# Layer 0 expert stage of a decoder trunk: the two remainders of the v blocks on VectorE, that of the u block on GpSimd

## The chip, the cores and the metric

The kernel runs on the 8 cores of one Trainium2 chip. Every core computes layer 0 in full for all 512 tokens, from its own copy of the tables, and layer 1 for its own 64 tokens. The cores exchange nothing, so the time of an execution is that of the core that ends last. Times are device microseconds of that core. A core has five engines, each with its own instruction stream: TensorE (PE in the rows), VectorE (DVE), ScalarE (ACT), GpSimd (POOL) and SyncE (SP, which here only issues DMAs).

## What is computed

The reference is a two-layer decoder trunk: a gated DeltaNet layer, then an attention layer, each followed by PEER expert layers. The stage of this document is the PEER layer of layer 0, which mixes experts out of a table of 16384 rows:

```python
hid = einsum('td,ted->te', xb, u_tab[ids])        # x . u of each chosen expert
act = gate * gelu(hid)
out = einsum('te,ted->td', act, v_tab[ids])       # sum of act * v
```

Each token chooses 128 experts. For the first three of the four token tiles (384 tokens) the kernel computes this densely: the whole table goes through TensorE in 128 blocks of 128 experts, with a gate matrix that is zero where an expert wasn't chosen. For the last tile (128 tokens) it gathers the chosen rows and works on them with VectorE.

## The kernel before, in words

Matrix products keep float32 precision by splitting: a tensor x is written as a high part (a cast to fp32r by ScalarE) and a remainder x - high, and three products are summed (high by high, high by remainder, remainder by high). Each block of u and each block of v needs one cast and one remainder of 128x1024, each block of activations one cast and one remainder of 128x384.

The hidden products of the first 64 blocks are made in an earlier stage and kept in device memory (`early`). The stage `peer_experts` (prefix `p0e`, line 2160 on) does the rest. It runs over 64 pairs; pair j holds one early block (v block 2j, whose activations come from memory) and one late block (v block 2j+1, whose hidden products are made here).

- SyncE loads, in this order for each pair: the u block of the late half (waits for the u remainder two pairs back, which frees the buffer), the early activations, the gates of block 2j and its v block, the gates of block 2j+1 and its v block. A v load waits for the v remainder three blocks back (`v_low`).
- TensorE: `mix(2j)`, `hide(j+1)`, `mix(2j+1)`. `mix` (line 2256) makes 18 matmuls of 512 columns and waits for the v remainder and the activation remainder of its block; `hide` (line 1813) makes 24 matmuls of 384 columns and waits for the u remainder (`u_low`).
- ScalarE: the casts of v (line 2281, waits for the load and for `mix` three blocks back), of u (2274) and of the activations (2286, 2290), and the Gelu of the hidden products (2297).
- VectorE: the multiplications by the gates (`weigh_early`, `weigh_late`, line 2357) and the remainders of the activations (2379, 2384). Then, for the last tile, two dot products a pair in the first 46 pairs (line 1837), the gate weights of these two (2401), and in every pair two sums `acc += weight * row` (line 1862).
- GpSimd: the remainders of u (`low_u`, 2322) and of v (`low_v`, 2326), and it issues the gathers of rows for the last tile, two u rows a pair in the first 46 pairs (line 1830, into four buffers) and two v rows in every pair (line 1854, into six buffers).

So there are two kinds of pairs: the first 46, with dot products, and the last 18, without. There are three buffers each for v, its high part and its remainder, two for u's. Each engine goes through its list in the written order, and a wait holds up all that stands behind it on that engine. All remainders are float32 `tensor_tensor` subtractions with both inputs in SBUF.

Of the kernel before, what the change touches and what calls it, by code (L numbers as in the profile page):

```python
# [10 lines left out]
ALU = mybir.AluOpType  # L11
# [1786 lines left out]
PAIRS = NKEYS // 2  # L1798
# [360 lines left out]
def peer_experts(nc, c, name, hTh, hTl, acc, x_last, ids, gate, hid_last, weight, u_tab, uT_tab, v_tab, gates, early):  # L2159
# [3 lines left out]
    VS = 3  # L2163
    RAW_U, RAW_V, RAW_G, RAW_E = 2, 3, 4, 3
    with Stage(nc, name) as s:
# [4 lines left out]
        v = [s.sb(f"v{i}", [P, D]) for i in range(RAW_V)]  # L2170
        vh = [s.sb(f"vh{i}", [P, D], F32R) for i in range(VS)]
        vl = [s.sb(f"vl{i}", [P, D], F32R) for i in range(VS)]
# [19 lines left out]
        u_high, u_low, v_high, v_low = (s.sem(n) for n in ("u_high", "u_low", "v_high", "v_low"))  # L2192
# [4 lines left out]
        f32 = lambda ap: ap.bitcast(F32)  # L2197
# [7 lines left out]
        with s.block() as block:  # L2205
# [61 lines left out]
            @block.scalar  # L2267
            def _(act):
                def split_u(j):
                    act.wait_ge(load_u[j % RAW_U], 16 * (j // RAW_U + 1))  # L2270

                    if j >= 2:
                        act.wait_ge(hid, j - 1)
                    nc.scalar.copy(rows(uTh[j % 2][:]), rows(u[j % RAW_U][:])).then_inc(u_high, 1)  # L2274

                def split_v(m):
                    act.wait_ge(load_v[m % RAW_V], 16 * (m // RAW_V + 1))

                    if m >= VS:
                        act.wait_ge(summed, m - VS + 1)  # L2280
                    nc.scalar.copy(vh[m % VS][:], v[m % RAW_V][:]).then_inc(v_high, 1)  # L2281

                def high_early(j):

                    act.wait_ge(early_gated, j + 1)
                    nc.scalar.copy(act_h[2 * j % 4][:], ge[j % RAW_E][:]).then_inc(early_high, 1)

                def high_late(j):
                    act.wait_ge(late_gated, j + 1)
                    nc.scalar.copy(act_h[(2 * j + 1) % 4][:], gel[j % 2][:]).then_inc(late_high, 1)  # L2290

                def gelu(j):

                    act.wait_ge(hid, j + 1)
                    if j >= 2:
                        act.wait_ge(late_low, j - 1)
                    nc.scalar.activation(gel[j % 2][:], hps[j % 2][:], ACT.Gelu).then_inc(gelued, 1)

                split_u(0)
                split_v(0)  # L2300
                high_early(0)
                split_v(1)
                split_u(1)
                gelu(0)
                for j in range(PAIRS):
                    split_v(2 * j + 2) if j + 1 < PAIRS else None
                    high_late(j)
                    if j + 1 < PAIRS:
                        high_early(j + 1)
                        gelu(j + 1)  # L2310
                        split_v(2 * j + 3)
                    if j + 2 < PAIRS:
                        split_u(j + 2)
                    if j < DOT_PAIRS:
                        act.wait_ge(dots.dotted, (j + 1) * PER_PAIR)
                        nc.scalar.activation(weight[:, part(j)], hid_last[:, part(j)], ACT.Gelu).then_inc(last_gelued, 1)

            @block.gpsimd
            def _(pool):
                def low_u(j):  # L2320
                    pool.wait_ge(u_high, j + 1)
                    nc.gpsimd.tensor_tensor(rows(uTl[j % 2][:]), rows(u[j % RAW_U][:]), f32(rows(uTh[j % 2][:])), ALU.subtract).then_inc(u_low, 1)  # L2322

                def low_v(m):
                    pool.wait_ge(v_high, m + 1)
                    nc.gpsimd.tensor_tensor(vl[m % VS][:], v[m % RAW_V][:], f32(vh[m % VS][:]), ALU.subtract).then_inc(v_low, 1)  # L2326

                def fetch_u(j):
                    for i in range(j * PER_PAIR, (j + 1) * PER_PAIR):
                        dots.fetch(pool, i)  # L2330

                def fetch_v(j):
                    for i in range(j * PER_PAIR, (j + 1) * PER_PAIR):
                        mixes.fetch(pool, i)

                fetch_u(0)
                fetch_v(0)
                low_u(0)
                low_v(0)
                low_v(1)  # L2340
                low_u(1)
                fetch_v(1)
                for j in range(PAIRS):
                    if j + 1 < DOT_PAIRS:
                        fetch_u(j + 1)
                    if j + 1 < PAIRS:
                        low_v(2 * j + 2)
                    if j + 2 < PAIRS:
                        fetch_v(j + 2)
                    if j + 1 < PAIRS:  # L2350
                        low_v(2 * j + 3)
                    if j + 2 < PAIRS:
                        low_u(j + 2)

            @block.vector
            def _(dve):
                mult = lambda out, g_m: nc.vector.tensor_tensor(out, out, flat(g_m), ALU.mult)  # L2357

                def weigh_early(j):
                    m = 2 * j  # L2360
                    dve.wait_ge(load_e[j % RAW_E], 16 * (j // RAW_E + 1))
                    dve.wait_ge(load_g[m % RAW_G], 16 * (m // RAW_G + 1))

                    if m >= 4:
                        dve.wait_ge(summed, m - 3)
                    mult(ge[j % RAW_E][:], g[m % RAW_G][:]).then_inc(early_gated, 1)

                def weigh_late(j):
                    m = 2 * j + 1
                    dve.wait_ge(gelued, j + 1)  # L2370
                    dve.wait_ge(load_g[m % RAW_G], 16 * (m // RAW_G + 1))
                    if m >= 4:
                        dve.wait_ge(summed, m - 3)
                    mult(gel[j % 2][:], g[m % RAW_G][:]).then_inc(late_gated, 1)

                def low_early(j):
                    dve.wait_ge(early_high, j + 1)
                    a = 2 * j % 4
                    nc.vector.tensor_tensor(act_l[a][:], ge[j % RAW_E][:], f32(act_h[a][:]), ALU.subtract).then_inc(early_low, 1)  # L2379

                def low_late(j):
                    dve.wait_ge(late_high, j + 1)
                    a = (2 * j + 1) % 4
                    nc.vector.tensor_tensor(act_l[a][:], gel[j % 2][:], f32(act_h[a][:]), ALU.subtract).then_inc(late_low, 1)

                weigh_early(0)
                low_early(0)
                for j in range(PAIRS):
                    weigh_late(j)
                    if j + 1 < PAIRS:  # L2390
                        weigh_early(j + 1)
                    low_late(j)
                    if j + 1 < PAIRS:
                        low_early(j + 1)
                    if j < DOT_PAIRS:
                        for i in range(j * PER_PAIR, (j + 1) * PER_PAIR):
                            dots.dot(dve, i)

                    if 1 <= j <= DOT_PAIRS:
                        dve.wait_ge(last_gelued, j)  # L2400
                        nc.vector.tensor_tensor(weight[:, part(j - 1)], weight[:, part(j - 1)], gate[:, part(j - 1)], ALU.mult).then_inc(last_weighed, 1)
                        dve.wait_ge(last_weighed, j)
                    for i in range(j * PER_PAIR, (j + 1) * PER_PAIR):
                        mixes.mix(dve, i)

                dve.wait_ge(summed, 2 * PAIRS)
                for t in range(DENSE_TILES):
                    for half in range(HALVES):
                        piece = acc[:, t, half * BANK:(half + 1) * BANK]
                        nc.vector.tensor_tensor(piece, piece, ops[t][half][:], ALU.add).then_inc(added, 1)  # L2410
                dve.wait_ge(added, DENSE_TILES * HALVES)
                dve.wait_ge(mixes.used, STEPS)
# [74 lines left out]
```

## Time and profile before

| | us |
|---|---|
| median of 3 timed runs | 2553.35 (2549.16 to 2553.4) |
| span of the profiled execution, slowest core (core 5) | 2551.1 |
| spans of all cores in it | 2526.0 to 2551.1 |
| busy in the span: PE, DVE, POOL, ACT | 2112.0, 1759.4, 1364.3, 751.3 |
| remainders of v on GpSimd (L2326, 128 of them) | 327.7, 2560 ns each |
| remainders of u on GpSimd (L2322, 64) | 159.1, 2486 ns each |
| early gate multiplications (L2357 p0e_ge, 64) | 217.0, 3390 ns each |

The profiled execution takes its span plus what lies around it; the span of its slowest core stands 2.2 us under the median of the timed runs. The stage runs from about 1240 to 2130 us of the span. A busy share over the whole span says little here, as the stages have different limits; what follows reads the stage's own stretches. "DMA share" is the mean busy share of a core's 16 DMA engines, PEclk the clock that TensorE was granted, as a share of full speed.

### The profile page before, as it was taken

Reading aid. Unit: us, or ns where it says so; the run is one execution under the profiler, and the core shown is the slowest. Engines: PE = TensorE matmul, PEld = TensorE weight load, DVE = VectorE, ACT = ScalarE, POOL = GpSimd, SP = SyncE. Lnnn points to the kernel's source line nnn. Section 1 sums busy time; section 2 is a strip of 40 time slices with the busy share of each in tenths; the row PEclk is TensorE's granted clock in tenths of the full one; section 3 lists DMA queues with packets and bytes.
Section 4 is the critical chain, followed back from the end, with each engine's and each line's share of the span. In section 5 each row is a group of like instructions: output and inputs, shape, how many; then the busy total and the mean of one; then the engine's idle time right before and its main releaser. Section 6 shows DMA issues by size and latency. Waiting matters only on the chain. (4 is left out here: it accounts for less than half of the span.)

```text
span 2551.1 us, 29167 instructions; the slowest of 8 cores (2526.0 to 2551.1 us)
## 1 busy us (share of the span) xinstructions
PE 2112.0 (83%) x10899; PEld 1771.6 (69%) x10899; DVE 1759.4 (69%) x2852; ACT 751.3 (29%) x1281; POOL 1364.3 (53%) x740
## 2 busy tenths in 40 slices
PE   6998788876998889666398889888989994986685
PEld 5885688875888888655377777777778884556332
DVE  3532655525896477899399999999997555337864
ACT  2223233322223333344133333333323332320100
POOL 3340100032346776776499999999997772001350
PEclk8999999988999999999699999999999997985798
DMA  4320000023235766234999999999988774428896
GB/s 117 99 83 1 2 1 1 1 83 99 70 124 178 227 199 196 82 132 149 300 311 301 304 304 299 303 299 309 295 295 267 263 255 122 154 66 280 285 337 237
DMA packets 200875, 473.89 MB, mean 186 GB/s; under 512 B 16512, under 2 KB 122464, under 8 KB 191904
## 3 DMA queue, kind: packets, MB, share of 16 engines
q1 hardware_dynamic: 144720, 231.37, 29.2%
q0 software_dynamic: 46224, 201.87, 23.3%
q10 hardware_dynamic: 9792, 38.80, 4.2%
q8 instruction: 87, 1.43, 0.2%
q14 instruction: 52, 0.43, 0.1%
HBM read 431.88 MB, written 40.11 MB: 185 GB/s over the span
## 5 line engine op out<-in xcount | busy, mean ns | idle before, releaser
L2326 POOL TENSOR_TENSOR p0e_vl<-p0e_v,p0e_vh 128x1024 fp32r<-128x1024 f32 x128 | 327.7, 2560 | 52.7 <-ACT p0e_vh L2281 50.9
L1813 PE MATMUL p0e_hps<-p0h_hTh,p0e_uTh 128*128 128x384 f32 x512 | 178.0, 348 | 106.8 <-POOL p0e_uTl L2322 106.8
L2357 DVE TENSOR_TENSOR p0e_ge<-p0e_ge,p0e_g 128x384 f32<-128x384 f32 x64 | 217.0, 3390 | 36.1 <-DMA p0e_g<-gates 36.1
L2256 PE MATMUL p0e_ops<-p0e_vh,p0e_acth 128*128 128x512 f32 x768 | 237.7, 390 | 1.4 <-DVE p0e_actl L2379 1.3
L2256 PE MATMUL p0e_ops<-p0e_vl,p0e_acth 128*128 128x512 f32 x768 | 237.1, 390 | 0.0
L2256 PE MATMUL p0e_ops<-p0e_vh,p0e_actl 128*128 128x512 f32 x768 | 237.1, 390 | 0.0
L1930 POOL TENSOR_TENSOR p0s_low<-p0s_raw,p0s_high 128x1024 fp32r<-128x1024 f32 x64 | 177.5, 2775 | 109.5 <-ACT p0s_high L2002 109.2
L1813 PE MATMUL p0s_qps<-p0h_hTh,p0s_high 128*128 128x384 f32 x512 | 181.8, 355 | 37.8 <-POOL p0s_low L1930 37.8
L1813 PEld LDWEIGHTS p0e_hps<-p0h_hTh,p0e_uTh 128*128 128x128 f32 x512 | 97.3, 190 | 127.1 <-POOL p0e_uTl L2322 126.4
L1862 DVE SCALAR_TENSOR_TENSOR trunk_h<-p0e_v_rows,p0h_weight,trunk_h 128x1024 f32<-128x1024 f32 x128 | 171.4, 1339 | 9.1 <-DVE trunk_h L1862 0.5
L1813 PE MATMUL p0s_qps<-p0h_hTl,p0s_high 128*128 128x384 f32 x512 | 176.6, 345 | 0.0
L1813 PE MATMUL p0s_qps<-p0h_hTh,p0s_low 128*128 128x384 f32 x512 | 176.3, 344 | 0.0
L1854 POOL DMA_INDIRECT p0e_v_rows<-in_v_dram,p0h_ids x128 | 160.2, 1251 | 27.1 <-issue 21.9
L1813 PE MATMUL p0e_hps<-p0h_hTl,p0e_uTh 128*128 128x384 f32 x512 | 172.7, 337 | 0.0
L1813 PE MATMUL p0e_hps<-p0h_hTh,p0e_uTl 128*128 128x384 f32 x512 | 172.7, 337 | 0.0
L2281 ACT CAST p0e_vh<-p0e_v 128x1024 fp32r<-128x1024 f32 x128 | 134.5, 1051 | 121.0 <-PE p0e_ops L2256 96.9
L2256 PEld LDWEIGHTS p0e_ops<-p0e_vl,p0e_acth 128*128 128x128 f32 x768 | 144.1, 188 | 31.1
L2256 PEld LDWEIGHTS p0e_ops<-p0e_vh,p0e_actl 128*128 128x128 f32 x768 | 144.1, 188 | 30.7
L1830 POOL DMA_INDIRECT p0e_u_rows<-in_u_dram,p0h_ids x92 | 138.9, 1509 | 48.7 <-POOLq L72 29.2
L2256 PEld LDWEIGHTS p0e_ops<-p0e_vh,p0e_acth 128*128 128x128 f32 x768 | 143.1, 188 | 27.7 <-POOL p0e_vl L2326 1.6
L2322 POOL TENSOR_TENSOR p0e_uTl<-p0e_u,p0e_uTh 128x1024 fp32r<-128x1024 f32 x64 | 159.1, 2486 | 0.5 <-ACT p0e_uTh L2274 0.5
L2124 PE MATMUL p0g_bank<-p0g_first,p0g_second 128*128 128x128 f32 x768 | 111.6, 291 | 53.9 <-POOL p0g_first L2106 46.3
(515 smaller groups left out, 5133.2 us busy)
## 6 DMA issues: line engine op xcount, KB each, us to landing
p0e_v<-in_v_dram SPq DMA_DIRECT2D x128, 512.0 KB
p0s_raw<-in_uT_dram SPq DMA_DIRECT2D x64, 512.0 KB
p0e_u<-in_uT_dram SPq DMA_DIRECT2D x64, 512.0 KB
p0e_g<-gates SPq DMA_DIRECT2D x128, 192.0 KB
gdnp_raw<-in_a_w_in_dram SPq DMA_DIRECT2D x16, 1024.0 KB
early<-p0s_gel ACTq DMA_DIRECT2D x64, 192.0 KB
p0e_ge<-early SPq DMA_DIRECT2D x64, 192.0 KB
p0s_raw<-in_peer_w_q_dram SPq DMA_DIRECT2D x8, 1024.0 KB
```

The lines of the kernel that those rows point to most:

```text
L1813: return self.nc.tensor.matmul(out, w[:, k, :], x[:, k, 0:DENSE], start=(i == 0), stop=(i == self.steps - 1))
L1830: self.nc.gpsimd.indirect_dma_start(self.rows[i % self.ring][:], None, self.u_tab, bass.IndirectOffsetOnAxis(ap=self.ids[:, at:at + 1], ax ...
L1854: self.nc.gpsimd.indirect_dma_start(self.rows[i % self.RING][:], None, self.v_tab, bass.IndirectOffsetOnAxis(ap=self.ids[:, i:i + 1], axis ...
L1862: self.nc.vector.scalar_tensor_tensor(self.acc, self.rows[i % self.RING][:], self.weight[:, i:i + 1], self.acc, ALU.mult, ALU.add).then_in ...
L1930: nc.gpsimd.tensor_tensor(uTl[n % 2], u[n % RAWS].rearrange("p (k n) -> p k n", n=P), uTh[n % 2].bitcast(F32), ALU.subtract).then_inc(u_lo ...
L2124: last = nc.tensor.matmul(bank[b][:, m, :], second[r][:, m, :], first[r][:, m, :], start=True, stop=True)
L2256: last = nc.tensor.matmul(ops[t][half][:], lhsT[m % 4][:, at], rhs[m % VS][:, half * BANK:(half + 1) * BANK], start=(m == 0 and n == 0), s ...
L2281: nc.scalar.copy(vh[m % VS][:], v[m % RAW_V][:]).then_inc(v_high, 1)
L2322: nc.gpsimd.tensor_tensor(rows(uTl[j % 2][:]), rows(u[j % RAW_U][:]), f32(rows(uTh[j % 2][:])), ALU.subtract).then_inc(u_low, 1)
L2326: nc.gpsimd.tensor_tensor(vl[m % VS][:], v[m % RAW_V][:], f32(vh[m % VS][:]), ALU.subtract).then_inc(v_low, 1)
L2357: mult = lambda out, g_m: nc.vector.tensor_tensor(out, out, flat(g_m), ALU.mult)
```

## The change

GpSimd's list loses `low_v`, which moves to VectorE with the same operands. There the remainder of v block 2j+2 stands behind `weigh_early(j+1)`, and that of block 2j+3 behind `low_early(j+1)`, in front of the dot products. On ScalarE the cast of v block 2j+3 moves ahead of the Gelu of pair j+1.

```diff
                     high_late(j)
                     if j + 1 < PAIRS:
                         high_early(j + 1)
+                        split_v(2 * j + 3)
                         gelu(j + 1)
-                        split_v(2 * j + 3)
...
-                def low_v(m):
-                    pool.wait_ge(v_high, m + 1)
-                    nc.gpsimd.tensor_tensor(vl[m % VS][:], v[m % RAW_V][:], f32(vh[m % VS][:]), ALU.subtract).then_inc(v_low, 1)
...
                 fetch_u(0)
                 fetch_v(0)
                 low_u(0)
-                low_v(0)
-                low_v(1)
                 low_u(1)
                 fetch_v(1)
                 for j in range(PAIRS):
                     if j + 1 < DOT_PAIRS:
                         fetch_u(j + 1)
-                    if j + 1 < PAIRS:
-                        low_v(2 * j + 2)
                     if j + 2 < PAIRS:
                         fetch_v(j + 2)
-                    if j + 1 < PAIRS:
-                        low_v(2 * j + 3)
-                    if j + 2 < PAIRS:
                         low_u(j + 2)
...
+                def low_v(m):
+                    dve.wait_ge(v_high, m + 1)
+                    nc.vector.tensor_tensor(vl[m % VS][:], v[m % RAW_V][:], f32(vh[m % VS][:]), ALU.subtract).then_inc(v_low, 1)
+
                 weigh_early(0)
+                low_v(0)
                 low_early(0)
+                low_v(1)
                 for j in range(PAIRS):
                     weigh_late(j)
                     if j + 1 < PAIRS:
                         weigh_early(j + 1)
+                        low_v(2 * j + 2)
                     low_late(j)
                     if j + 1 < PAIRS:
                         low_early(j + 1)
+                        low_v(2 * j + 3)
                     if j < DOT_PAIRS:
```

## Rows read from the trace of the kernel before

**Rows 1.** View of all cores: span and mean granted clock.
```profile
core 2: 2549.2 us, clock 0.919
core 5: 2551.1 us, clock 0.934
```

**Rows 2.** Core 5, busy time of each engine by stretch, named in its first line.
```profile
core 5: us, PE busy (x) PEld busy (x) DVE busy (x) ACT busy (x) POOL busy (x), PEclk, DMA share, GB/s
1300.00:1850.00 550.00, 490.02 (x2330) 420.70 (x2329) 539.71 (x429) 175.06 (x273) 515.48 (x272) 1.00 0.94 302
1950.00:2090.00 140.00, 140.00 (x681) 123.80 (x680) 81.85 (x70) 48.44 (x69) 105.21 (x57) 1.00 0.78 262
2440.00:2500.00 60.00, 43.58 (x94) 17.52 (x92) 31.44 (x65) 2.08 (x11) 25.82 (x23) 0.97 0.99 340
```

**Rows 3.** ScalarE timeline (start us, us), casts of u; first four core 5, last two core 2.
```profile
1294.02 1.06 ACT L2274 CAST p0e_uTh<-p0e_u 128x1024 fp32r<-128x1024 f32 x1
...
1889.23 1.05 ACT L2274 CAST p0e_uTh<-p0e_u 128x1024 fp32r<-128x1024 f32 x1
...
2089.76 1.05 ACT L2274 CAST p0e_uTh<-p0e_u 128x1024 fp32r<-128x1024 f32 x1
...
2102.15 1.05 ACT L2274 CAST p0e_uTh<-p0e_u 128x1024 fp32r<-128x1024 f32 x1
...
1294.64 1.05 ACT L2274 CAST p0e_uTh<-p0e_u 128x1024 fp32r<-128x1024 f32 x1
...
1882.60 1.05 ACT L2274 CAST p0e_uTh<-p0e_u 128x1024 fp32r<-128x1024 f32 x1
```

**Rows 4.** Core 5, 1300 to 1850, groups: busy us, mean ns, idle before, releaser.
```profile
L2326 POOL TENSOR_TENSOR p0e_vl<-p0e_v,p0e_vh 128x1024 fp32r<-128x1024 f32 x77 | 196.6, 2553 | 1.5
...
L1813 PE MATMUL p0e_hps<-p0h_hTh,p0e_uTh 128*128 128x384 f32 x312 | 108.4, 347 | 60.0 <-POOL p0e_uTl L2322 60.0
...
L2281 ACT CAST p0e_vh<-p0e_v 128x1024 fp32r<-128x1024 f32 x78 | 82.0, 1051 | 67.2 <-PE p0e_ops L2256 59.3 <-issue 5.4 <-DMA p0e_v<-in_v_dram 2.5
...
L2297 ACT ACTIVATE p0e_gel<-p0e_hps 128x384 f32<-128x384 f32 x39 | 19.2, 493 | 138.4 <-PE p0e_hps L1813 138.4
```

**Rows 5.** Core 5, VectorE timeline of one pair: start us, us, instruction.
```profile
1500.91 0.55 DVE L2384 TENSOR_TENSOR p0e_actl<-p0e_gel,p0e_acth 128x384 fp32r<-128x384 f32 x1
...
1502.05 1.22 DVE L1837 SCALAR_TENSOR_TENSOR p0e_u_rows<-p0e_u_rows,p0h_x_last 128x1024 f32<-128x1024 f32 x1
...
1503.19 1.22 DVE L1837 SCALAR_TENSOR_TENSOR p0e_u_rows<-p0e_u_rows,p0h_x_last 128x1024 f32<-128x1024 f32 x1
...
1504.34 2.35 DVE L2401 TENSOR_TENSOR p0h_weight<-p0h_weight,p0h_gate 128x2 f32<-128x2 f32 x1
...
1506.73 2.69 DVE L1862 SCALAR_TENSOR_TENSOR trunk_h<-p0e_v_rows,p0h_weight,trunk_h 128x1024 f32<-128x1024 f32 x2
...
1509.33 0.55 DVE L2357 TENSOR_TENSOR p0e_gel<-p0e_gel,p0e_g 128x384 f32<-128x384 f32 x1
...
1509.80 5.58 DVE L2357 TENSOR_TENSOR p0e_ge<-p0e_ge,p0e_g 128x384 f32<-128x384 f32 x1
```

**Rows 6.** Core 5, GpSimd timeline of the same pair.
```profile
1500.72 1.09 POOL L1830 DMA_INDIRECT p0e_u_rows<-in_u_dram,p0h_ids  x1 [0.16 <-issue]
...
1502.08 2.00 POOL L1830 DMA_INDIRECT p0e_u_rows<-in_u_dram,p0h_ids  x1 [0.27 <-issue]
...
1504.09 2.59 POOL L2326 TENSOR_TENSOR p0e_vl<-p0e_v,p0e_vh 128x1024 fp32r<-128x1024 f32 x1
...
1510.25 2.41 POOL L2326 TENSOR_TENSOR p0e_vl<-p0e_v,p0e_vh 128x1024 fp32r<-128x1024 f32 x1
...
1512.60 2.37 POOL L2322 TENSOR_TENSOR p0e_uTl<-p0e_u,p0e_uTh 128x1024 fp32r<-128x1024 f32 x1
```

**Rows 7.** Core 2, busy time by stretch; columns as in the first line of Rows 2.
```profile
1300.00:1420.00 120.00, 108.23 (x518) 93.08 (x517) 117.78 (x97) 38.50 (x60) 111.93 (x60) 1.00 0.96 306
1440.00:1580.00 140.00, 140.00 (x593) 123.79 (x592) 137.38 (x112) 43.76 (x69) 130.49 (x70) 0.81 0.97 304
1300.00:1850.00 550.00, 512.65 (x2352) 444.04 (x2351) 539.77 (x432) 176.77 (x275) 512.84 (x275) 0.95 0.97 305
1950.00:2090.00 140.00, 140.00 (x679) 123.58 (x678) 82.08 (x68) 47.91 (x69) 107.80 (x57) 1.00 0.89 262
```

## The prediction

> **What bounds the kernel now.** I read the view of all cores first [rows 1]. Core 5 is the slowest, with a span of 2551.1 us; its profile page is the one shown. The median of the three timed runs is 2553.35 us, so a profiled span stands about 2 us under a time, and my sums are made on spans and 2 us are added. Core 2 ends only 1.9 us earlier, which matters at the end: the time is that of whichever core is last.
>
> Then the stretches of the stage that the diff touches [rows 2]. The stage runs 64 pairs of blocks. In the first 46 VectorE also takes two dot products of the last token tile per pair, in the last 18 it doesn't. In the first stretch TensorE is busy 490 of 550 us, in the second all of 140 us: the second is bound by TensorE, the first is not. The pace is read from ScalarE's cast of u, once a pair [rows 3]: on core 5 (1889.23 - 1294.02) / 42 = 14.17 us a pair in the first part, 2102.15 - 2089.76 = 12.39 us in the second; on core 2 (1882.60 - 1294.64) / 42 = 14.00 us. TensorE's work for a pair is the same in both parts, so 12.39 us is its own pace at full clock, and the first part loses 14.17 - 12.39 = 1.78 us a pair. The groups of instructions put that idle time in one place: the hidden matmuls wait 60.0 us in 39 pairs, 1.5 us each, for GpSimd's remainder of u [rows 4].
>
> Why that remainder is late is in the timelines of VectorE and GpSimd for one pair [rows 5, 6]. A gating multiplication of 128x384 takes 0.55 us at 1509.33 and 5.58 us at 1509.80. During the long one GpSimd runs two remainders back to back, 1510.25 to 1514.97, and VectorE ends 0.4 us after the second. The multiplication of 128x2 takes 2.35 us and ends with the remainder that runs beside it. So a two-input VectorE instruction and a GpSimd remainder exclude one another here. Adding what excludes: VectorE's own steps, from start to start, are 2 x 0.5 (remainders of act; one shown) + 2 x 1.14 (dots) + 0.1 + 2.69 (both mixes) + 2 x 0.47 (gates) = 7.0 us; GpSimd's three remainders are 2.59 + 2.41 + 2.37 = 7.37 us. Together 14.4 us, and this pair lasts from 1500.91 to about 1515.3, 14.4 us. The first part is bound by this sum. The Trainium skill, SBUF — State Buffer, Who interferes with whom, says that a VectorE instruction with two SBUF inputs and a GpSimd instruction that reads SBUF take turns, the second waiting in full; the trace agrees, with 5.58 us for a 0.55 us instruction.
>
> **The change, part by part.**
> Removed: two of GpSimd's three remainders, 2 x about 2.5 us a pair (2553 ns is the mean of 77) [rows 4].
> Added: the same two on VectorE, 128x1024 each. No such instruction is in this stage on VectorE. Nearest are the dots, 128x1024 with two tensor inputs, 1.14 us from start to start; scaling the 128x384 gate (0.47 us, again start to start) at the same slope gives the same 1.14. The dearer bound is a mix, 2.69 / 2 = 1.34 us. I take 1.14: neither output depends on the instruction before, as with the dots. So 2.3 us a pair (at most 2.7), and below 2 x 0.94, twice the gate's cost, it cannot go.
> The excluding sum becomes 7.0 + 2.3 + 2.4 = 11.7 us (at most 12.1), below TensorE's 12.39: the turn-taking stops being the bound in the first part.
> Moved on ScalarE: the cast of the odd v block now stands ahead of the Gelu of the next pair. It waits for the even mix on TensorE to end, the Gelu for the hidden matmuls that follow that mix, so the cast's 1.05 us [rows 4] fits in the 4.1 us between the two (a third of 12.39: one hidden group and two mixes of 9216 columns each). Cost nothing; with the old order the cast would come 4 us later.
> New waits on VectorE: each v remainder waits for its cast, and what stands behind it waits too. Behind the odd one are dots, weights, mixes, and the next pair's gates. From the end of the even mix to the remainder of the late activation that TensorE needs next: cast 1.15, v remainder 1.14, dots 2.3, weights 0.1, mixes 2.7, GpSimd's u remainder in the way 2.4, gates 1.0, v remainder 1.14, act remainder 0.5 = 12.4 us. TensorE needs it after two hidden groups and two mixes, 16.5 us. Slack 4.1 us a pair: hidden. If the cover were gone, every us over it would cost 46 us in the first part.
> GpSimd's queue: the row gathers no longer stand behind v remainders. They cost GpSimd 1 us alone and 2.00 us beside a dot, while the dot is not lengthened (1.22 us both times) [rows 5, 6]. Four gathers of up to 2 us, one u remainder of 2.4 us and a wait of up to 1.3 us for VectorE make 11.7 us: GpSimd keeps up. Its u remainder is ready about 12.8 us after the even mix begins (the hidden group ends at 8.3, then Gelu 0.5, cast of u 1.05, a wait of 0.5 or so for VectorE, 2.4 of its own) and is needed at 16.5.
> SyncE's queue: a v load waits for the v remainder three blocks back, which now comes earlier; the load then has about 13 us until its cast. It stands ahead of the next u load, and both come earlier with it.
>
> **What is late next.** TensorE at 12.39 us, or the DMA. Read the last two columns of [rows 2, 7]. The first part moves 302 GB/s on core 5 at a DMA share of 0.94, core 2 305 at 0.97. In the gathering at the program's end the share is 0.99 on core 5, at 340 GB/s [rows 2], so a share near 1.0 is reachable and I read it as the ceiling. If a packet costs the same after the change, a pair can't take less than share times pace: 0.94 x 14.17 = 13.3 us on core 5 and 0.97 x 14.00 = 13.6 us on core 2. The bytes are 302 x 14.17 = 4.28 MB a pair; TensorE's pace would want 345 GB/s.
> Core 2 has another limit: from 1440 to 1580 its granted clock is 0.81 (a mean of the two levels 1.2 and 2.4 GHz, after 120 us at 1.00 with TensorE nine tenths busy), and TensorE is busy in all 140 us [rows 7]. TensorE is there the bound already, for about 12 pairs, and the change gives them nothing.
> So core 5 wins (14.17 - 13.3) x 46 = 40 us and comes to 2511. Core 2 wins 34 pairs x about 0.4 to 0.5 us = 14 to 17 us (13.5 to 13.6 against 14.0) and comes to 2534 at most. The last core is then core 2 or one like it: 2549 - 17 + 2 = 2534; I say 2532, as both digits of the share are rounded. Fill, tail and the last 18 pairs bring nothing: TensorE has no gap there.
>
> **The rivals.**
> A (forecast, 0.55): DMA sets the pace, 2510 to 2545.
> B (0.15): packets get cheaper when the turn-taking stops, and the first part goes at TensorE's pace or near it. For it: in the second part the share is 0.78 on core 5 at 262 GB/s, which is 336 GB/s at a share of one, against 321 in the first. Against: core 2 has 0.89 at 262, which is 294. Time: core 5 wins 1.78 x 46 = 82 us, core 2 (14.0 - 12.39) x 34 = 55 us to 74 if its clock holds: 2472 to 2510. The Trainium skill, HBM Reference, Specifications (TRN2), gives a core about 358 GB/s when both of a pair stream; 345 GB/s is under that, so by this rule B would hold; this trace shows 340 at the program's end and no more than 305 in this stage.
> C (0.18): no measurable difference, 2546 to 2558. The DMA is the bound already on core 2's kind, or the clock falls for longer as TensorE works more densely; the port's sum was then only as long as what else there was. Against: core 5's share of 0.94, and TensorE's waits fall on GpSimd, hardly on loads.
> D (0.12): slower. VectorE becomes a chain that stands still: the odd v remainder waits for its cast in front of dots and mixes, and the dots then wait for gathered rows. Its sum is 11.7 us, so it decides from 14.0 - 11.7 = 2.3 us of standing still a pair. At 3 us a pair takes 14.7, and core 5 loses 0.5 x 46 = 25 us: 2578. Against: the 4.1 us of slack, and the gathers are issued a pair ahead. For: VectorE is in order and has two new waits a pair.
> That the change doesn't do what it says has no room: both remainders leave GpSimd for all 128 blocks.
>
> **How the numbers follow.** Forecast 2532 us, likeliest case's own range 2510 to 2545. The 8 in 10 range must hold A, C and most of B: 2482 to 2556. This kernel can be told from no change at about 0.2%, 5 us: faster is A and B and a little of C, 0.72; same 0.16; slower 0.12.
>
> **What would show it.** After the change VectorE's gate should take about 0.55 us or at most some 3 (one GpSimd remainder in its way), never 5.6; the v remainder on VectorE about 1.2 us. The pace of the u cast in the first part should be 13.2 to 13.6 us with a DMA share of 0.98 or more. A pace near 12.4 with a share below 0.95 is B. A share still at 0.94 to 0.97 with a pace of 14 is C. VectorE idle ahead of the v remainder by over 2 us a pair, with TensorE waiting for VectorE, is D. The second part should stay at 12.39. I am wrong most easily in the price of a packet under full load.

## The result and the profile after

The changed kernel takes 2536.91 us (median of 21 runs, kernel before beside it 2557.28); the ratio is 0.9906, 95% interval [0.9886, 0.9925]. The medians hold some executions in which a die runs at a lower clock; the ratios and the profiles leave them out (without them this median is 2532.68 us), so that times are compared below by the ratios. The forecast was 2532 us, 21 us under the time before; 0.9% is 24 us. In the profiled execution the span of the slowest core went from 2551.1 to 2525.5 us.

View of all cores, changed kernel:

```profile
core 2: 2525.5 us, clock 0.929
core 5: 2503.6 us, clock 0.933
core 7: 2522.5 us, clock 0.928
```

Against [rows 1], core 5 wins 47.5 us and core 2, again the last, 23.7 us.

Busy time by stretch, core 5 and then core 2 (columns: length, busy PE, PEld, DVE, ACT, POOL with instruction counts, PEclk, DMA share, GB/s):

```profile
1300.00:1800.00 500.00, 469.91 (x2224) 407.54 (x2223) 422.60 (x482) 169.66 (x259) 284.44 (x185) 0.99 0.97 317
1930.00:2040.00 110.00, 110.00 (x535) 97.19 (x534) 60.78 (x72) 39.03 (x54) 47.99 (x27) 1.00 0.79 262
...
1300.00:1800.00 500.00, 473.30 (x2238) 410.27 (x2238) 424.35 (x487) 171.52 (x263) 304.05 (x186) 0.99 0.96 316
1440.00:1580.00 140.00, 131.22 (x619) 113.25 (x618) 112.47 (x131) 45.32 (x70) 81.47 (x51) 0.99 0.98 323
```

In [rows 2] VectorE and GpSimd were busy 98% and 94% of the first part; now it is 85% and 57%, TensorE rises from 89% to 94%, and the DMA from 302 to 317 GB/s. The last 18 pairs are as before, TensorE busy throughout. The pace is read from the casts of u again; first and last in the first part, core 5 (41 pairs) and core 2 (40 pairs):

```profile
1293.56 1.04 ACT L2274 CAST p0e_uTh<-p0e_u 128x1024 fp32r<-128x1024 f32 x1
...
1849.62 1.05 ACT L2274 CAST p0e_uTh<-p0e_u 128x1024 fp32r<-128x1024 f32 x1 [1.88 <-DMA p0e_u<-in_uT_dram]
...
1304.42 1.04 ACT L2274 CAST p0e_uTh<-p0e_u 128x1024 fp32r<-128x1024 f32 x1
...
1837.08 1.04 ACT L2274 CAST p0e_uTh<-p0e_u 128x1024 fp32r<-128x1024 f32 x1
```

That is 556.06 / 41 = 13.56 us on core 5 (14.17 in [rows 3]) and 532.66 / 40 = 13.32 us on core 2 (14.00). Over all eight cores, read the same way between 1290 and 1850 us, the paces were 13.95 to 14.17 us with a median of 14.00 and are now 13.30 to 13.57 with a median of 13.37: core 5 was the slowest of them before. Between 0.6 and 0.7 us times 46 pairs is 28 to 31 us; the rest of the 24 and 47 us by core is how the cores enter the stage and where they differ later, for instance core 5's first cast of u is at 1228.8 us now and was at 1239.3.

Who waits for whom shows what the bound has become. VectorE's timeline over one pair of core 2:

```profile
1514.67 1.23 DVE L2377 TENSOR_TENSOR p0e_vl<-p0e_v,p0e_vh 128x1024 fp32r<-128x1024 f32 x1 [1.67 <-issue]
1515.81 0.55 DVE L2373 TENSOR_TENSOR p0e_actl<-p0e_gel,p0e_acth 128x384 fp32r<-128x384 f32 x1
1516.28 0.55 DVE L2368 TENSOR_TENSOR p0e_actl<-p0e_ge,p0e_acth 128x384 fp32r<-128x384 f32 x1
1518.02 1.23 DVE L2377 TENSOR_TENSOR p0e_vl<-p0e_v,p0e_vh 128x1024 fp32r<-128x1024 f32 x1 [1.19 <-ACT p0e_vh L2281]
1519.16 1.22 DVE L1837 SCALAR_TENSOR_TENSOR p0e_u_rows<-p0e_u_rows,p0h_x_last 128x1024 f32<-128x1024 f32 x1
...
1520.31 1.22 DVE L1837 SCALAR_TENSOR_TENSOR p0e_u_rows<-p0e_u_rows,p0h_x_last 128x1024 f32<-128x1024 f32 x1
...
1521.45 2.35 DVE L2398 TENSOR_TENSOR p0h_weight<-p0h_weight,p0h_gate 128x2 f32<-128x2 f32 x1
1523.84 2.68 DVE L1862 SCALAR_TENSOR_TENSOR trunk_h<-p0e_v_rows,p0h_weight,trunk_h 128x1024 f32<-128x1024 f32 x2
1526.43 0.55 DVE L2346 TENSOR_TENSOR p0e_gel<-p0e_gel,p0e_g 128x384 f32<-128x384 f32 x1
1526.90 0.55 DVE L2346 TENSOR_TENSOR p0e_ge<-p0e_ge,p0e_g 128x384 f32<-128x384 f32 x1
```

The gates take 0.55 us and no more 5.58 [rows 5]. One instruction still stands beside a GpSimd remainder, the small multiplication with 2.35 us; GpSimd's u remainder runs from 1520.96 to 1523.78. The v remainders take 1.23 us, 1.14 from start to start, and the second one stands behind a wait for ScalarE. ScalarE waits in turn; waits and groups of core 2, 1300 to 1800 (engine and line, waited for: us in total, times, longest; then two groups):

```profile
ACT p0e_vh L2281 <- DMA p0e_v<-in_v_dram: 155.5, 44, 7.6
DVE p0e_vl L2377 <- ACT p0e_vh L2281: 62.3, 32, 7.3
PEld p0e_ops L2256 <- DVE p0e_vl L2377: 23.1, 13, 3.8
PE p0e_ops L2256 <- DVE p0e_actl L2373: 20.8, 15, 3.5
PE p0e_hps L1813 <- POOL p0e_uTl L2322: 4.4, 5, 1.5
```
```profile
L2322 POOL TENSOR_TENSOR p0e_uTl<-p0e_u,p0e_uTh 128x1024 fp32r<-128x1024 f32 x38 | 111.9, 2946 | 161.2 <-ACT p0e_uTh L2274 161.1
...
L2346 DVE TENSOR_TENSOR p0e_ge<-p0e_ge,p0e_g 128x384 f32<-128x384 f32 x37 | 20.4, 552 | 4.4 <-issue 4.4
```

In [rows 4] the casts of v waited 2.5 us for loads and 59.3 for TensorE. Now they wait 155.5 us for loads, VectorE's remainders wait for the casts, and TensorE for the remainders. TensorE's wait for the u remainder went from 60.0 us to 4.4. The chain starts at the DMA.

### The profile page after: what moved, and what is told of

It reads as the page before. It is cut to its first block and busy times, and to the rows that moved or that the text cites. A ratio compares the mean times of both kernels' runs of the same rounds, so it can differ in the third digit from the quotient of the medians.

```text
span 2525.5 us, 29167 instructions; the slowest of 8 cores (2499.8 to 2525.5 us)
## 1 busy us (share of the span) xinstructions
PE 2116.7 (84%) x10899; PEld 1778.9 (70%) x10899; DVE 1641.2 (65%) x2980; ACT 755.0 (30%) x1281; POOL 1051.3 (42%) x612
## 5 line engine op out<-in xcount | busy, mean ns | idle before, releaser
L2322 POOL TENSOR_TENSOR p0e_uTl<-p0e_u,p0e_uTh 128x1024 fp32r<-128x1024 f32 x64 | 178.1, 2783 | 305.6 <-ACT p0e_uTh L2274 305.6
L2256 PE MATMUL p0e_ops<-p0e_vh,p0e_acth 128*128 128x512 f32 x768 | 243.0, 398 | 36.1 <-DVE p0e_actl L2373 32.0
L2377 DVE TENSOR_TENSOR p0e_vl<-p0e_v,p0e_vh 128x1024 fp32r<-128x1024 f32 x128 | 156.6, 1224 | 176.7 <-ACT p0e_vh L2281 143.7
L1854 POOL DMA_INDIRECT p0e_v_rows<-in_v_dram,p0h_ids x128 | 167.6, 1310 | 41.9 <-issue 34.1
L1862 DVE SCALAR_TENSOR_TENSOR trunk_h<-p0e_v_rows,p0h_weight,trunk_h 128x1024 f32<-128x1024 f32 x128 | 176.7, 1380 | 9.2 <-DVE trunk_h L1862 0.5
L1837 DVE SCALAR_TENSOR_TENSOR p0e_u_rows<-p0e_u_rows,p0h_x_last 128x1024 f32<-128x1024 f32 x92 | 146.0, 1623 | 0.0
L2124 PEld LDWEIGHTS p0g_bank<-p0g_first,p0g_second 128*128 128x128 f32 x768 | 95.1, 195 | 71.0 <-POOL p0g_first L2106 58.6
L1830 POOL DMA_INDIRECT p0e_u_rows<-in_u_dram,p0h_ids x92 | 121.8, 1324 | 55.0 <-POOLq L72 29.2
```

What stands on the lines that cost most here:

```text
L1830: self.nc.gpsimd.indirect_dma_start(self.rows[i % self.ring][:], None, self.u_tab, bass.IndirectOffsetOnAxis(ap=self.ids[:, at:at + 1], ax ...
L1837: self.nc.vector.scalar_tensor_tensor(u, u, 1.0, self.x, ALU.mult, ALU.mult, accum_out=self.hid[:, at:at + 1]).then_inc(self.dotted, 1)
L1854: self.nc.gpsimd.indirect_dma_start(self.rows[i % self.RING][:], None, self.v_tab, bass.IndirectOffsetOnAxis(ap=self.ids[:, i:i + 1], axis ...
L1862: self.nc.vector.scalar_tensor_tensor(self.acc, self.rows[i % self.RING][:], self.weight[:, i:i + 1], self.acc, ALU.mult, ALU.add).then_in ...
L2124: last = nc.tensor.matmul(bank[b][:, m, :], second[r][:, m, :], first[r][:, m, :], start=True, stop=True)
L2256: last = nc.tensor.matmul(ops[t][half][:], lhsT[m % 4][:, at], rhs[m % VS][:, half * BANK:(half + 1) * BANK], start=(m == 0 and n == 0), s ...
```

## The experiments

Ratios are taken to the kernel before on the same chip; the experiments ran on several chips. A pace is that of the u casts between 1290 and 1850 us.

**e1: the cast order alone**, in the kernel before.

```diff
                         high_early(j + 1)
+                        split_v(2 * j + 3)
                         gelu(j + 1)
-                        split_v(2 * j + 3)
```

> The kernel before with one part of the change alone: ScalarE casts the odd v block ahead of the next pair's Gelu; all remainders stay on GpSimd. Theory (in the kernel before, VectorE and GpSimd take turns and their sum of 14.0 to 14.2 us sets the pair): nothing of that sum changes, so the pace of the u cast stays 14.0 to 14.2 us and the time is within 0.3% of the kernel before. Rival (the earlier cast is what helped, as TensorE gets its v block sooner): pace 13.3 to 13.6 us and some 20 us off, a ratio near 0.991.

Two times can be compared, 2560.13 and 2563.22 us, with a median of 2560.77 of the kernel before: no interval, but no sign of 20 us either. Core 5 (first and last cast, then the stretch):

```profile
1298.43 1.04 ACT L2274 CAST p0e_uTh<-p0e_u 128x1024 fp32r<-128x1024 f32 x1
...
1847.24 1.04 ACT L2274 CAST p0e_uTh<-p0e_u 128x1024 fp32r<-128x1024 f32 x1
...
1300.00:1800.00 500.00, 466.04 (x2128) 403.92 (x2126) 490.72 (x389) 160.10 (x247) 468.90 (x249) 0.94 0.96 304
```

548.81 / 39 = 14.07 us, VectorE busy 98% as before. The order of the casts brings nothing by itself that can be seen.

**e2: the odd v remainder alone on VectorE.**

```diff
+                def low_v_odd(m):
+                    dve.wait_ge(v_high, m + 1)
+                    nc.vector.tensor_tensor(vl[m % VS][:], v[m % RAW_V][:], f32(vh[m % VS][:]), ALU.subtract).then_inc(v_low_odd, 1)
...
                     if j + 1 < PAIRS:
                         low_early(j + 1)
+                        low_v_odd(2 * j + 3)
...
-                    if j + 1 < PAIRS:
-                        low_v(2 * j + 3)
```

> Only the odd v remainder on VectorE (with a semaphore of its own), the even one and u's on GpSimd; ScalarE's order as in the changed kernel. Theory: the sum of turns becomes 7.0 + 1.14 + 2 x 2.4 = 12.9 us, already under what the DMA needs for a pair (13.2 to 13.6 us), so nearly all of the gain comes with half of the move: ratio 0.990 to 0.994, pace 13.3 to 13.7. Rival (the gain goes with the work taken off GpSimd, DMA is no limit): half of the gain, ratio 0.995, pace 13.8.

2545.76 us, ratio 0.9913 [0.9863, 0.9962]. Pace on core 5 (1841.74 - 1290.05) / 41 = 13.46 us:

```profile
1300.00:1800.00 500.00, 471.50 (x2220) 407.55 (x2220) 461.20 (x445) 168.79 (x259) 396.22 (x224) 0.99 0.98 317
```

On core 5, the fastest, one remainder off GpSimd gives the same 317 GB/s, and VectorE has already 8% of idle time there. The other cores say less: their paces are 13.52 to 13.96 us at 306 to 315 GB/s, and the median of all eight is 13.59, against 14.00 before the change and 13.37 after it. So half of the move brings about two thirds of the gain in pace. The interval of the ratio holds the rival's 0.995 too; that something else than the turns begins to stop the gain is likely from this run, and is shown only by the next two.

**e3 and e4: half of each v load left out**, in the changed kernel and in the kernel before.

```diff
-                    sp.dma_start(v[m % RAW_V][:], v_v[block_of(m)]).then_inc(load_v[m % RAW_V], 16)
+                    part = slice(0, D if m < RAW_V else BANK)
+                    sp.dma_start(v[m % RAW_V][:, part], v_v[block_of(m)][:, part]).then_inc(load_v[m % RAW_V], 16)
```

> The changed kernel with v loads of the first 512 of 1024 columns only, from the fourth block on (the other half of v's buffers keeps old rows, so the dense half of the output is not the reference's). All instructions stay, 0.79 MB of 4.27 MB a pair goes. DMA theory: a pair needs about 13.4 x 0.81 = 10.9 us of DMA, so TensorE's pace of 12.4 to 12.6 us sets the first part: about 0.9 x 46 = 40 us under the changed kernel, ratio to the kernel before 0.973 to 0.980. Rival (VectorE's chain with its new waits sets the pace of 13.4): no gain over the changed kernel, ratio 0.990.

> The same half v loads in the kernel before (the same part of the output left out). Port theory: the pace stays 14.0 to 14.2 us, the DMA share falls from 0.94 to about 0.80, the time is within 0.3% of the kernel before. Rival (in the kernel before the DMA is the bound on the slow cores already): ratio 0.985 to 0.992 and a pace below 13.8.

The 0.79 MB in the first of these was a slip: a pair has two v blocks, so 0.52 MB of 4.27 go, and scaled by bytes the DMA needs 13.4 x 0.88 = 11.8 us, still under TensorE. Measured: e3 2489.85 us, ratio 0.9743 [0.9683, 0.9803]; e4 2562.6 us, ratio 1.0011 [0.9988, 1.0033]. Core 5, e3 first:

```profile
1291.03 1.05 ACT L2275 CAST p0e_uTh<-p0e_u 128x1024 fp32r<-128x1024 f32 x1 [1.35 <-DMA p0e_u<-in_uT_dram]
...
1846.96 1.04 ACT L2275 CAST p0e_uTh<-p0e_u 128x1024 fp32r<-128x1024 f32 x1
...
1300.00:1800.00 500.00, 500.00 (x2423) 441.71 (x2422) 451.52 (x531) 187.35 (x285) 359.64 (x202) 1.00 0.97 304
```
```profile
1300.00:1800.00 500.00, 448.88 (x2131) 385.16 (x2130) 490.70 (x391) 160.22 (x248) 468.78 (x250) 1.00 0.86 267
```

e3 goes at 555.93 / 45 = 12.35 us a pair, TensorE busy all of 500 us: with fewer bytes the changed kernel reaches the pace that TensorE had alone in the last 18 pairs, and VectorE's order with its two new waits allows it. e4 keeps 14.05 us. The same bytes are worth 1.6% after the change (0.9906 against 0.9743, some 42 us) and nothing before it. Together the two say that the turn-taking was the bound before and the loads are after.

Note e3's share of 0.97 beside a busy TensorE: a share near one alone is no proof that the DMA is the bound. Nor is it a price. In e4 it was expected to fall to 0.80; core 5 shows 0.86 and core 2, at a pace of (1846.03 - 1299.53) / 39 = 14.01 us, shows this:

```profile
1300.00:1800.00 500.00, 451.54 (x2142) 387.50 (x2141) 490.61 (x392) 160.92 (x250) 466.06 (x251) 1.00 0.94 268
```

With 12% fewer bytes the packets of a pair take 0.94 x 14.01 = 13.2 us there, where they took 0.97 x 14.00 = 13.6: 3% less. Whether the shorter rows (2 KB for 4 KB) cost more per byte, or packets last longer where there is room, is not separated.

**e7: four buffers for raw v blocks.** The question is whether v loads that go out too late, or their throughput, are the limit.

```diff
-    RAW_U, RAW_V, RAW_G, RAW_E = 2, 3, 4, 3
+    RAW_U, RAW_V, RAW_G, RAW_E = 2, 4, 4, 3
```

> The changed kernel with four buffers for raw v blocks instead of three, so a v load goes out one block earlier; bytes and instructions are the same. Theory (DMA throughput): the share goes from 0.96 or 0.97 to 0.98 or 0.99 at most, the pace loses 0.1 to 0.3 us, 3 to 12 us under the changed kernel, ratio 0.986 to 0.990. Rival (the v loads' latency, not throughput, holds ScalarE's casts up: these waited 155.5 us for v loads on core 2 between 1300 and 1800): the pace falls to 12.6 or less, ratio 0.980 or less.

2547.72 us, ratio 0.9943 [0.9913, 0.9974]. Core 5 goes at (1844.17 - 1290.52) / 40 = 13.84 us:

```profile
1300.00:1800.00 500.00, 458.38 (x2154) 395.88 (x2155) 411.83 (x471) 164.91 (x253) 276.30 (x181) 0.99 0.97 309
```

Both expectations missed: the fourth buffer makes it no faster, if anything some us slower, at the same share and 8 GB/s less. The profiled execution is one of the two slowest of ten, but the ratio agrees with it; over its eight cores the pace is 13.42 to 13.96 us, median 13.70.

The edit does less than its heading says. Two waits stand ahead of a v load in SyncE's list, one for a buffer of gates (line 2219) and one for a raw v buffer (line 2223), and it shortens only the second. SyncE's waits on core 2 from 1300 to 1800, in the changed kernel and in e7:

```profile
SPq L2219 <- DVE p0e_gel L2346: 118.7, 28, 7.4
SPq L2223 <- DVE p0e_vl L2377: 69.7, 36, 4.2
...
SPq L2219 <- DVE p0e_gel L2346: 136.0, 34, 9.5
SPq L2223 <- DVE p0e_vl L2377: 43.4, 21, 3.7
```

In sum SyncE waits 188 us in the one and 179 in the other: the v loads went out a little earlier, not each by a block. What became of them stands in the view of the DMA issues (its last number is the median in us from issue to landing). Core 2, 1300 to 1800, in the kernel before, in the changed one (e9) and in e7:

```profile
p0e_v<-in_v_dram SPq DMA_DIRECT2D x72, 512.0 KB, 9.0
...
p0e_v<-in_v_dram SPq DMA_DIRECT2D x74, 512.0 KB, 16.7
...
p0e_v<-in_v_dram SPq DMA_DIRECT2D x72, 512.0 KB, 18.4
```

In the changed kernel a v load stands in the queue almost twice as long as before, and longer still where more of them are let in. That speaks for throughput and against loads that are merely issued late, and it is the best evidence here; more gate buffers, which would free the other wait, were not tried. Why the rate falls a little isn't settled by this run.

**e5 and e11: the dots spread over three of every four pairs**, in the changed kernel, so that their gathers (two rows of 512 KB a pair) partly move into the 18 pairs in which the DMA had room.

```diff
+        DOTS_IN = [4 * k // 3 for k in range(DOT_PAIRS)]
...
-                    if j + 1 < DOT_PAIRS:
-                        fetch_u(j + 1)
+                    if j + 1 in DOTS_IN:
+                        fetch_u(DOTS_IN.index(j + 1))
...
-                    if j < DOT_PAIRS:
-                        for i in range(j * PER_PAIR, (j + 1) * PER_PAIR):
+                    if j in DOTS_IN:
+                        k = DOTS_IN.index(j)
+                        for i in range(k * PER_PAIR, (k + 1) * PER_PAIR):
                             dots.dot(dve, i)
```

(the Gelu and the weights of a group follow it in the same way)

> The changed kernel with the 46 groups of two dot products (their u gathers, Gelu and weights) in three of every four pairs up to pair 60, in place of every one of the first 46 pairs. Theory (the first part is bound by DMA throughput, the last 18 pairs by TensorE with the DMA share at 0.78): a pair's mean bytes fall from 4.27 to 4.0 MB in 61 pairs, so 13.4 x 0.94 = 12.6 us a pair: 61 x 12.6 + 3 x 12.4 = 806 us for the stage against 46 x 13.4 + 18 x 12.4 = 840 us now. Some 30 us under the changed kernel, ratio to the kernel before 0.976 to 0.982. Rival (the pace of 13.4 comes from VectorE's order and waits, with dots or without): 61 x 13.4, about 15 us over the changed kernel, ratio 0.997.

> The changed kernel with the dots spread over three of every four pairs once more, in more rounds, since e5_spread_dots had only four times. If the gain over the changed kernel is real, the ratio to the kernel before is 0.980 to 0.987, clear of the changed kernel's 0.9886 to 0.9925; the rival, that e5 was a lucky draw and the spread is worth only what e8_before_spread showed (0.4%), gives 0.987 to 0.990.

e5: 2521.64 us, ratio 0.9831 [0.9791, 0.9871]. e11: 2524.08 us, ratio 0.9807 [0.9716, 0.9897]. e5, core 5, pace (1837.52 - 1300.04) / 42 = 12.80 us, and later:

```profile
1300.00:1800.00 500.00, 487.87 (x2342) 427.00 (x2341) 415.09 (x458) 176.56 (x264) 296.41 (x176) 1.00 0.98 314
1930.00:2040.00 110.00, 108.66 (x526) 95.37 (x526) 94.87 (x105) 40.97 (x60) 63.28 (x38) 1.00 0.97 314
```

The ratio of e5 falls just short of the 0.976 to 0.982 that were expected, that of e11 is at the lower end of its forecast. The first part is 0.76 us a pair faster than in the changed kernel; the rate in GB/s is the same, 314 against 317, and now holds to the end of the stage. 314 GB/s x 12.80 us = 4.02 MB, 317 x 13.56 = 4.30 MB: the pace follows the bytes. This version beats both kernels, by about 0.8% over the changed one in e5, whose interval lies clear of the changed kernel's; e11's own interval is too wide to add to that.

**e8: the same spread in the kernel before.**

> The spread of e5_spread_dots in the kernel before: remainders of v on GpSimd, 46 groups of dots in three of every four pairs. Turn-taking theory: a pair with dots still takes 14.0 to 14.2 us, one without takes 12.4 (TensorE), so 46 x 14.1 + 18 x 12.4 = 872 us in whatever order they stand: ratio 0.998 to 1.003. Rival (the spread helps by itself, through the DMA, and owes nothing to the move of the remainders): ratio 0.985 to 0.992.

2547.93 us, ratio 0.9962 [0.9947, 0.9977]: outside of what I expected, well short of the rival. Core 2's pace is (1837.35 - 1300.92) / 40 = 13.41 us:

```profile
1300.00:1800.00 500.00, 471.85 (x2242) 405.21 (x2241) 467.57 (x365) 167.16 (x254) 463.39 (x242) 1.00 0.91 298
1930.00:2040.00 110.00, 103.64 (x493) 88.86 (x492) 103.43 (x80) 37.68 (x58) 101.95 (x54) 1.00 0.91 298
```

My sum took 12.4 us for a pair without dots. By turns alone such a pair needs 14.1 - 2.3 = 11.8, and the buffers carry the 0.6 us over to its neighbours: 0.75 x 14.1 + 0.25 x 11.8 = 13.5 us, near the 13.41 measured. This sum was made after the run, and no further run tests it. VectorE is 94% busy and the bytes go at 298 GB/s, under the 314 of e5: both fit a spread that stays bound by the turns without the move. So of the 1.7 to 1.9% of the two parts together, the spread alone gives 0.4% and the move alone 0.9%; the rest comes only where both are there.

**e6, e9 and e10: the changed kernel with ScalarE's old order, and itself again.** e6 and e10 undo the exchange of `split_v` and `gelu` shown under e1.

> The changed kernel with ScalarE's old order, the odd v cast behind the next pair's Gelu. The cast then comes about 4.1 us later, with VectorE's v remainder, dots and mixes behind it, and the slack that I counted for that chain was 4.1 us. Theory (DMA sets the pace, the slack was there): 0 to 10 us over the changed kernel, ratio to the kernel before 0.990 to 0.995. Rival (the chain over VectorE has no slack, so each us that the cast comes later is a us of the pair): pace beyond 14.5 us, ratio 1.01 or more.

> The changed kernel once more, beside e8 and e10 on one chip, so that e10 has a direct partner. Ratio to the kernel before 0.989 to 0.993 and a pace of 13.2 to 13.6 us if the first result stands; the rival is a chip on which the DMA leaves less, ratio 0.995.

> The changed kernel with ScalarE's old order again, since the first try gave one time only that can be compared. DMA theory: 0 to 10 us over the changed kernel beside it (its profiled pace was 13.5 to 13.65 against 13.3 to 13.6). Rival: the chain over VectorE has no slack and the pair takes 4 us more, ratio over 1.01; the first profile speaks against it already.

e6 gave one time that can be compared, 2536.34 us. On one chip: the changed kernel (e9) 2538.93 us, ratio 0.9937 [0.9906, 0.9969]; with the old order (e10) 2531.6 us, ratio 0.9890 [0.9864, 0.9916]. Core 2 of e10, pace (1844.81 - 1298.77) / 41 = 13.32 us:

```profile
1300.00:1800.00 500.00, 474.23 (x2249) 411.39 (x2248) 428.63 (x488) 170.22 (x261) 300.37 (x190) 0.99 0.98 320
```

The old order costs nothing that can be seen; that e10 is even 7 us under e9 lies within the two intervals. So that part of the change could have been left out. But the run tests less than was meant, for the odd cast doesn't come 4 us later. One pair of e10, core 2: the cast of the even v block, the Gelu, the cast of the odd one.

```profile
1516.81 1.05 ACT L2281 CAST p0e_vh<-p0e_v 128x1024 fp32r<-128x1024 f32 x1 [3.02 <-DMA p0e_v<-in_v_dram]
...
1519.30 0.49 ACT L2297 ACTIVATE p0e_gel<-p0e_hps 128x384 f32<-128x384 f32 x1 [0.61 <-PE p0e_hps L1813]
...
1520.91 1.05 ACT L2281 CAST p0e_vh<-p0e_v 128x1024 fp32r<-128x1024 f32 x1 [1.12 <-DMA p0e_v<-in_v_dram]
```

The odd cast stands 4.10 us behind the even one, against 3.35 in the changed kernel's pair shown above (casts at 1513.58 and 1516.93), and in both it waits last for its load. Where the loads decide, the Gelu is over before the block has landed. The 4.1 us of slack that the prediction counted for the chain over VectorE were therefore not put to the test by this exchange.

## Why the prediction was right, and where a step missed

**What bounded the kernel before**: right, and shown. GpSimd's and VectorE's turns added up to the pair; e4 takes 12% of the bytes away without effect, and e2 and the changed kernel shorten the sum and win.

**The price of the v remainder**: 1.14 us from start to start was taken, 1.14 measured. GpSimd's u remainder was counted at 2.4 us and takes 2.95 in the mean (core 2), since it now often begins beside a VectorE instruction and waits for it. Its cover held: TensorE waits 4.4 us for it in 500.

**What is late next**: right in kind. The sum said 13.3 us a pair on core 5 and 13.6 on core 2; measured were 13.56 and 13.32, the other way round. The step that failed is "if a packet costs the same after the change": on core 2 share times pace was 0.97 x 14.00 = 13.6 us of DMA time a pair and is now 0.96 x 13.32 = 12.8; on core 5 it was 13.3 and is 0.97 x 13.56 = 13.2. The share of a core doesn't price its packets: e4's core 2 kept 97% of their time with 88% of the bytes. That the mean of the two paces, 13.44, meets the mean of the two forecasts, 13.45, is then partly luck. What held through the variants, within some 5%, is a rate: 304 to 321 GB/s. The ceiling of the share was put at 0.98 or more; the profiles show 0.96 to 0.99.

**Which core is last**: the argument failed, though its number came out near. I held that core 2 wins only 34 of 46 pairs, as its clock would be down for twelve of them, and so 14 to 17 us. In the profile after, the granted clock of that stretch is 0.99 where it had been 0.81 [rows 7], and the core wins 23.7 us of span. A stretch of low clock in one execution is no property of a core. Nor was the 0.81 a mean of two levels, as I had read it: in the kernel before, core 2 shows the same 0.81 in 10 us as in 140, and a 512-column matmul of `mix` takes 433 ns there in the mean, where it took 390.

```profile
1440.00:1450.00 10.00, 10.00 (x45) 8.78 (x44) 9.74 (x11) 3.47 (x6) 9.38 (x5) 0.81 0.94 282
1500.00:1510.00 10.00, 10.00 (x45) 9.05 (x44) 9.85 (x9) 3.23 (x5) 9.50 (x5) 0.81 0.99 328
```

What makes it come isn't settled; in e1, where the turns are as before, core 5 had 0.94 over the first part. Without the deduction core 2 would have been given 46 x 0.4 to 0.5 = 18 to 23 us in place of 14 to 17, so the error in the sum was small: 4 to 6 us.

**The rivals**: B (TensorE's pace) is refuted for the changed kernel, 13.3 to 13.6 us, and is what e3 shows with fewer bytes. By the per-core memory rate of the Trainium skill's HBM Reference, Specifications (TRN2), about 358 GB/s with both cores of a pair streaming, it would have held, as 345 were wanted; the first parts of the changed kernel and of its variants with whole v loads lie at 304 to 321 on all their cores, so here the measurement decides against it. C (nothing to be seen) fell to the ratio. D (VectorE's new waits) fell to the ratio and to e3: VectorE does wait, 62.3 us in 500, but for casts that wait for loads, and with lighter loads the same order runs at TensorE's pace.

**The shared turns**: what the Trainium skill, SBUF — State Buffer, Who interferes with whom, says of two-input instructions agrees with the runs: the gate beside GpSimd remainders took 5.58 us, the same instruction without them 0.55.

## What to carry to other kernels

Where two engines exclude one another, add up their durations: a remainder costs 2.4 us of the common time on GpSimd and 1.14 on VectorE, so it is cheaper on the engine that looks the busier one, whose busy time falls from 98% to 85%. Then ask at once what the shorter sum will hit, with bytes a pair over the rate that the cores reach together; here half of the move already brought two thirds of the gain in pace, and the next gain came from moving gathers to where the DMA had room. An experiment that takes bytes away, in both kernels, tells the two bounds apart in one go, where the DMA share alone can't. And before a buffer is added, look at all the waits in front of the load: a second one can hold it just as long.

## What the runs showed that was not expected

A fourth buffer for v (e7) made the pair no shorter, 13.84 us against 13.56 on core 5, at the same share. And the rate at which a core is served in the first part changes little with how the requests are arranged: over the eight cores it is 315 to 321 GB/s in the changed kernel, 306 to 317 in e2, 309 to 315 in e5, 311 to 321 in e10 and 308 to 315 in e7, at shares of 0.96 to 0.99. The gathering at the program's end, in rows of 8 KB, had reached 340 [rows 2]. At that rate the 4.28 MB of a pair would take 12.6 us, near TensorE's pace; at 317 they take 13.5. The cause of the difference was not tried.
